# RWKV time mix: last state, output and group norm in two halves of the heads, values centred ahead, two weight splits moved; the skip term of the state-space layer summed in PSUM

### What is the reference?

```python
y = ssd_chunked(xg, dt.reshape(b, s, G, R), A.reshape(G, R), Bm..., Cm...)
y = y + ssd_D.reshape(G, R)[:, :, None] * xg          # the skip term
y = gated_rmsnorm(y.reshape(b, s, SSD_INNER), z, ssd_norm_w)   # starts with y * silu(z)
```

```python
def _rwkv7_step(state, inp):
    r_t, w_t, k_t, v_t, a_t, b_t = inp
    sa = jnp.einsum('bhvk,bhk->bhv', state, a_t)
    state = (state * w_t[:, :, None, :] + sa[..., None] * b_t[:, :, None, :]
             + v_t[..., None] * k_t[:, :, None, :])
    return state, jnp.einsum('bhvk,bhk->bhv', state, r_t)
...
_, ys = lax.scan(_rwkv7_step, state0, xs)              # y: one row of 64 for each token and head
mean = jnp.mean(y, axis=-1, keepdims=True)
var = jnp.mean(jnp.square(y - mean), axis=-1, keepdims=True)
y = ((y - mean) * lax.rsqrt(var + GN_EPS)).reshape(b, s, d) * ln_w + ln_b
bonus = jnp.sum(rh * kh * r_k, axis=-1, keepdims=True) * vh
return ((y + bonus.reshape(b, s, d)) * g) @ w_o
```

### What does the change do?

In the RWKV layer the value rows are centred on VectorE before the recurrence (GpSimd adds the mean back in the bonus term), so that both mean and centring steps of the group norm go. The last state (chunk 2), the output carried from it and the second tile's norm are made in two halves of 8 heads, interleaved with the last chunk maps. ScalarE rounds tile 0 of `rw_o` some levels earlier, which lets GpSimd start that tile's remainder earlier; the remainder of tile 2 moves from GpSimd to VectorE, behind the turn of the output. In the SSD layer ScalarE makes the skip term by four 64-column copies with a scale (before, VectorE made it for the first tile and GpSimd for the second), and TensorE adds it to the output in PSUM by a product with the identity; VectorE's additions go. The diff, without its tables of PSUM units:

```diff
@@ -562,6 +564,8 @@
         chunk_s = [ap.rearrange("p (h n) -> p h n", n=HD)
                    for ap in (buf(1)[:, D:D + 512], buf(1)[:, D + 512:2 * D], buf(8)[:, 0:512])]
 
+        v_mean = sml("dt", 32)
+
         def by64(c):
             return slice(CH * c, CH * c + CH)
 
@@ -679,13 +683,7 @@
                     x_dt(q + 1)
                 if q < 14:
                     decay_operand(q + 2)
-                if t == 0:
-                    continue
-                if q >= 2:
-                    pool.wait_ge(sem("ssd_y"), q - 1)
-                pool_step(pool.tensor_tensor(heads(y_part[:, q % 2, :]), heads(xs_tok[:, t, g * 256:(g + 1) * 256]),
-                                             row_heads(row1("D", HEADS), HD, g), ALU.mult), "ssd_skip")
-            pool.wait_ge(sem("ssd_y"), 16)
+            pool.wait_ge(sem("ssd_y"), GROUPS)
             full(pool, "sc_out", 7)
             all_read(pool, "ssd_out", 8)
             row(buf(7), a["ln1"]).then_inc(sem("ln_in"), 16)
@@ -777,11 +775,11 @@
             pool.wait_ge(sem("bonus"), 1)
             all_read(pool, "g2", 4)
             pool_step(pool.tensor_tensor(heads(buf(11)), heads(buf(10)), spread(sml("dec", 32), HD), ALU.mult))
+            pool_step(pool.tensor_tensor(heads(buf(11)), heads(buf(11)), spread(v_mean, HD), ALU.add))
             pool_step(pool.tensor_tensor(tok(buf(11)), tok(buf(11)), rows(buf(12)[:, D:2 * D], NT), ALU.add))
             pool_step(pool.tensor_tensor(tok(buf(11)), tok(buf(11)), g_tok, ALU.mult))
             pool_step(pool.tensor_tensor(g_tok, g_tok, rows(buf(12)[:, 0:D], NT), ALU.mult), "y_parts")
             rest_of_tiles("rw_o", 1)
-            rest_of_tiles("rw_o", 3, 2)
 
 
         @block.tensor
@@ -1217,9 +1215,11 @@
                 pe.wait_ge(sem("ssd_scores"), q + 1)
                 claim(pe, "ssd", 4 * q + 2)
                 for h in range(HPG):
-                    mm = pe.matmul(pb("ssd", 4 * q + 2)[:, h * HD:(h + 1) * HD], ssd_s[:, q % 2, h, :],
-                                   ssd_xdt[:, q % 2, h * HD:(h + 1) * HD], start=True, stop=True)
-                filled(mm, "ssd", 4 * q + 2)
+                    pe.matmul(pb("ssd", 4 * q + 2)[:, h * HD:(h + 1) * HD], ssd_s[:, q % 2, h, :],
+                              ssd_xdt[:, q % 2, h * HD:(h + 1) * HD], start=(h == 0), stop=False, skip_group_check=True)
+                pe.wait_ge(sem("ssd_skip"), q + 1)
+                filled(pe.matmul(pb("ssd", 4 * q + 2)[:, 0:256], ident, y_part[:, q % 2, :], start=False, stop=True,
+                                 skip_group_check=True), "ssd", 4 * q + 2)
                 if t == 0:
                     if q == 0:
                         all_read(pe, "BT", 2)
@@ -1500,48 +1500,53 @@
                 filled(head_products(unit("yq", q), lambda h, c: mq[q][by64(c), h, 3, :],
                                      lambda h, c: u_rw[by64(c), t, head_cols(q, h)]), "rk", rk("yq", q))
 
-            def chain(c):
+            def chain(c, half=None):
 
                 t, at = c // 2, by64(c % 2)
-                dst = unit("s", c)
-                for h in range(RW_H):
+                first, count, n = (0, 8, 0) if half is None else (4 * half, 4, half)
+                own = range(2 * first, 2 * (first + count))
+                dst = unit("s", c, n)
+                for h in own:
                     p, j, cols = h // 2, h % 2, slice(h * HD, (h + 1) * HD)
                     out = dst[by64(j), p * HD:(p + 1) * HD]
-                    pe.matmul(out, b_hat[at, t, cols], u_rw[at, t, cols], start=(p == 0), stop=False,
+                    pe.matmul(out, b_hat[at, t, cols], u_rw[at, t, cols], start=(p == first), stop=False,
                               skip_group_check=True)
                     mm = pe.matmul(out, k_hat[at, t, cols], v_rw[at, t, cols], start=False, stop=(c == 0),
                                    skip_group_check=True)
                 if c:
                     mm.then_inc(sem("rk_h"), 1)
-                    pe.wait_ge(sem("rk_h"), c)
-                    for q in (2 * t, 2 * t + 1):
+                    pe.wait_ge(sem("rk_h"), c + n)
+                    for q in (2 * t, 2 * t + 1) if half is None else (2 * t + half,):
                         was_read(pe, "rk", rk("g", q))
                     was_read(pe, "rk", rk("s", c - 1))
-                    for h in range(RW_H):
+                    for h in own:
                         p, j = h // 2, by64(h % 2)
                         mm = pe.matmul(dst[j, p * HD:(p + 1) * HD], chunk_g[j, c - 1, p, :], chunk_s[c - 1][j, p, :],
                                        start=False, stop=True, skip_group_check=True)
-                filled(mm, "rk", rk("s", c))
-
-            def carried_out(t):
-
-                for q in (2 * t, 2 * t + 1):
+                filled(mm, "rk", rk("s", c, n))
+
+            def carried_out(t, half=None):
+
+                for q in (2 * t, 2 * t + 1) if half is None else (2 * t + half,):
                     for n in range(1 + t):
                         was_read(pe, "rk", rk("q", q, n))
-                dst = [unit("y", t + 1, j) for j in range(2)]
+                own = range(8) if half is None else range(4 * half, 4 * half + 4)
+                n = 2 * half if half else 0
+                dst = [unit("y", t + 1, n + j) for j in range(2)]
                 for c in range(2 * t, 2 * t + 2):
                     if c == 0:
                         continue
-                    was_read(pe, "rk", rk("s", c - 1))
-                    for p in range(8):
+                    was_read(pe, "rk", rk("s", c - 1, half if half and c == 3 else 0))
+                    for p in own:
                         for j in range(2):
                             mm = pe.matmul(dst[j][by64(c % 2), p * HD:(p + 1) * HD], art[by64(j), p, 1, by64(c)],
                                            chunk_s[c - 1][by64(j), p, :], start=True, stop=True)
-                            if c == 2 * t + 1 and p == 7:
-                                filled(mm, "rk", rk("y", t + 1, j))
+                            if c == 2 * t + 1 and p == own[-1]:
+                                filled(mm, "rk", rk("y", t + 1, n + j))
 
             for q in range(2):
                 products(q)
+            pe.wait_ge(sem("v_centred"), 1)
             for q in range(2):
                 value_sums(q)
             for lv in range(6):
@@ -1568,10 +1573,12 @@
                     level(q, lv)
             for q in (2, 3):
                 solved(q)
-            for q in (2, 3):
-                chunk_maps(q)
-            chain(2)
-            carried_out(1)
+            chunk_maps(2)
+            chain(2, 0)
+            chunk_maps(3)
+            carried_out(1, 0)
+            chain(2, 1)
+            carried_out(1, 1)
             for i in range(4):
                 if i % 2 == 0:
                     pe.wait_ge(sem("rw_y"), i // 2 + 1)
@@ -1812,26 +1819,47 @@
             for t in range(NT):
                 full(act, "dec", t)
                 step.read(fn(sml("dec", HEADS, t * HEADS), pb("dec", t)[:, 0:HEADS], ACT.Exp), "dec", t)
+            def gated_rows(q):
+
+                if q < GROUPS:
+                    was_read(act, "ssd", 4 * q + 2)
+                else:
+                    act.wait_ge(sem("ssd_y"), q - GROUPS + 1)
+
+            def skip(q):
+
+                t, g = q // GROUPS, q % GROUPS
+                if q >= 2:
+                    full(act, "ssd", 4 * (q - 2) + 2)
+                for h in range(HPG):
+                    ins = fn(y_part[:, q % 2, h * HD:(h + 1) * HD],
+                             xs_tok[:, t, g * 256 + h * HD:g * 256 + (h + 1) * HD], ACT.Copy,
+                             scale=row1("D", HEADS)[:, g * HPG + h:g * HPG + h + 1])
+                ins.then_inc(sem("ssd_skip"), 1)
+
             def square(q):
 
-                act.wait_ge(sem("ssd_y"), q + 1)
+                gated_rows(q)
                 step(fn(square_out, y_q[:, q, :], ACT.Square, accum_out=sml("sq", 1, q)))
 
+            skip(0)
             for q in range(16):
                 full(act, "ssd", 4 * q + 1)
                 step.read(fn(ssd_e[:, q % 2, :], pb("ssd", 4 * q + 1), ACT.Exp), "ssd", 4 * q + 1)
+                if q < 15:
+                    skip(q + 1)
                 if 1 <= q <= 8:
                     full(act, "ssd", 4 * q - 1)
                     step.read(fn(ssd_state[:, q - 1, :], pb("ssd", 4 * q - 1)[:, 0:256], ACT.Copy), "ssd", 4 * q - 1)
                 if q == 11:
                     round_tile("sc_out", 2, turn=True)
                 if q == 13:
-                    act.wait_ge(sem("ssd_y"), GROUPS)
+                    was_read(act, "ssd", 4 * (GROUPS - 1) + 2)
                     fn(rbuf(5), buf(11), ACT.Copy).then_inc(sem("scv_hi"), 1)
                 if q >= 2:
                     square(q - 2)
             square(14)
-            act.wait_ge(sem("ssd_y"), 16)
+            gated_rows(15)
```

(112 more changed lines are left out.)

### What did one profiled run look like?

How to read it: one execution, slowest core, us unless ns; L and a number is a source line. 1 busy time by engine, 2 the same in 40 slices (tenths; PEclk the granted TensorE clock), 3 DMA queues, 4 the chain that set the end, 5 groups by cost and what they waited for, 6 DMA issues and landing times.

```text
span 1955.7 us, 29751 instructions
## 1 busy us (share of the span) xinstructions
PE 1774.3 (91%) x12406; PEld 1270.9 (65%) x12406; DVE 929.4 (48%) x1370; ACT 657.8 (34%) x886; POOL 506.5 (26%) x369
## 2 busy tenths in 40 slices
PE   5989998999869999999999589889997979969998
PEld 2889996696534444444444266678886749857887
DVE  4286625766721212122222665454447765665553
ACT  3454345342301111111111344344434353234442
POOL 0268887200133444454453100000000003200000
PEclk9999999899879999999999788889998989989999
DMA  8545551166699998979988532155553400023442
GB/s 352 184 155 178 193 187 51 57 226 235 243 425 423 417 385 326 395 296 421 358 330 348 203 114 101 65 189 193 193 193 139 163 22 25 4 87 135 183 179 104
DMA packets 64970, 414.41 MB, mean 212 GB/s; under 512 B 20612, under 2 KB 20628, under 8 KB 24528
## 3 DMA queue, kind: packets, MB, share of 16 engines
q0 software_dynamic: 37808, 218.05, 27.8%
q1 hardware_dynamic: 26624, 192.95, 26.7%
q10 hardware_dynamic: 416, 1.66, 0.2%
HBM read 550.99 MB, written 2.10 MB: 283 GB/s over the span
## 4 chain that ended last, share of the span: by engine, by line
PE 76%; DVE 11%; DMA 7%; issue 3%; ACT 3%; POOL 1%; DVEq 0%; POOLq 0%; ACTq 0%
PE ps L1066 12%; PE ps L807 10%; PE ps L808 10%; PE ps L809 10%; PE ps L1085 6%; PE ps L845 4%; PE ps L843 4%; PE ps L844 4%; PE ps L1099 3%; PE ps L1430 3%; PE ps L861 2%; PE ps L1052 1%; DMA ring<-in_moe_dn,arena 1%; DMA arena<-in_moe_dn,arena 1%; PE ps L1466 1%
## 5 line engine op out<-in xcount | busy, mean ns | idle before, releaser
L808 PE MATMUL ps<-ring_lo,arena_r 128*128 128x512 f32 x888 | 355.9, 401 | 0.0
L1066 PE MATMUL ps<-arena 128*32 128x512 f32 (+2 forms) x832 | 243.9, 601 | 6.6 <-DMA spare<-in_moe_gu,arena 3.5
L807 PE MATMUL ps<-arena_r 128*128 128x512 f32 x528 | 211.4, 400 | 9.2 <-DVE arena_r L2203 9.2
L845 PE MATMUL ps<-arena_r,ring_lo 128*128 128x256 f32 x768 | 218.0, 284 | 0.0
L809 PE MATMUL ps<-arena_r 128*128 128x512 f32 x528 | 207.6, 393 | 0.0
L1066 PE MATMUL ps<-ring,arena 128*32 128x512 f32 (+2 forms) x560 | 201.4, 600 | 2.9 <-DMA ring<-in_moe_gu,arena 0.7
L808 PEld LDWEIGHTS ps<-ring_lo,arena_r 128*128 128x128 f32 x888 | 171.7, 193 | 35.9
L2177 DVE TENSOR_TENSOR ring_lo<-ring,arena_r 128x2048 fp32r<-128x2048 f32 x66 | 150.8, 2292 | 77.3 <-ACT arena_r L1617 77.1
L1617 ACT ACTIVATE high<-ring 128x2048 fp32r<-128x2048 f32 x62 | 118.6, 1916 | 128.4 <-PE ps L843 67.6
L843 PE MATMUL ps<-arena_r,high 128*128 128x256 f32 x528 | 149.8, 284 | 3.0 <-DVE ring_lo L2177 1.4
L2553 DVE SCALAR_TENSOR_TENSOR arena<-ps,arena 128x256 f32<-128x256 f32 x38 | 18.4, 484 | 280.0 <-ACT arena L1741 280.0
(11 more groups left out here) (454 smaller groups left out, 3622.8 us busy)
## 6 DMA issues: line engine op xcount, KB each, us to landing
ring<-in_weights SPq DMA_DIRECT2D x183, 1024.0 KB, 4.8
arena<-in_ln POOLq DMA_DIRECT2D x2, 1024.0 KB, 7.6
arena<-in_lora POOLq DMA_DIRECT2D x1, 1152.0 KB, 5.5
arena<-in_x POOLq DMA_DIRECT2D x1, 1024.0 KB, 12.8
h_rows<-arena ACTq DMA_DIRECT2D x1, 1024.0 KB, 13.4
arena<-in_bands POOLq DMA_DIRECT2D x1, 1024.0 KB, 12.0
arena<-in_rw_kk_ka POOLq DMA_DIRECT2D x2, 512.0 KB, 7.6
arena<-in_rw_w0a POOLq DMA_DIRECT2D x1, 1024.0 KB, 4.7
```

Of the source, the lines that this page charges most:

```text
L807: head = pe.matmul(dst, hi, w, start=start, stop=False, skip_group_check=True)
L808: pe.matmul(dst, hi, rest, start=False, stop=False, skip_group_check=True)
L845: mm = pe.matmul(dst, rest, hi[:, k, :], start=False, stop=(k == count - 1))
L1066: mm = pe.matmul(pb("moe", mu("gu", i))[at, :], x_cols[:, k, at], gu_w[s % SETS][:, k * 512:(k + 1) * 512], start=(k == 0), stop=(k == KC ...
```

### What were the times without the change?

| what | before |
|---|---|
| time, median of 3 runs (lowest to highest) | 1955.96 us (1952.69 to 1961.37) |
| the profiled execution's own time / its span | 1957.46 us / 1955.7 us |
| TensorE matmul busy; weight load | 1774.3 us (91%); 1270.9 us (65%) |
| VectorE; ScalarE; GpSimd busy | 929.4; 657.8; 506.5 us |
| chain that ended last, by engine | PE 76%, DVE 11%, DMA 7%, issue 3%, ACT 3% |
| mean granted TensorE clock | 0.950 |
| SSD steps 7 to 15, start of one score product on VectorE to the next | 3.12 to 3.15 us |

### What was predicted before the run?

Where the change acts, VectorE's wait was taken to end last, not TensorE's; in the SSD TensorE takes over as the bound. Savings of 4.8 + 3.8 + 0 = 8.6 us gave 1947 us, range 1941 to 1953.

### Faster or slower?

Change in run time: -0.61%.

| what | before | after |
|---|---|---|
| time, median (lowest to highest of 5 runs each) | 1958.78 us (1952.69 to 1961.37) | 1944.92 us (1943.8 to 1948.49) |
| ratio after / before, 95% interval | | 0.9939 [0.9918, 0.9960] |
| the profiled execution's own time / its span | 1957.46 / 1955.7 us | 1944.92 / 1942.9 us |

The change makes the kernel 0.61% faster (0.40% to 0.82%). The medians are 13.9 us apart, the means of the five (1957.78 and 1945.81 us) 12.0. The page after: the span, then busy time by engine.

A forecast was written before the change was run, and what follows sets the result against it.

The forecast's parts named there:

- The middle (fourth level to chunk maps): Middle of the RWKV levels: remainder rounded earlier runs while VectorE reads PSUM, mean and centring go; about 4.8 us saved.
- The tail (chunk maps to turns): Behind the last product, until the output's turns: 11.88 us on VectorE become about 8.1, so 3.8 us saved.
- half of the squares moves under TensorE's work: RWKV tail: besides mean and centring (2.7 us), half the squares is hidden, against smaller instructions and one more root.
- Centring the values: In front of the RWKV recurrence: the 4.9 us it adds on VectorE lies where VectorE idles 6.86 us.
- The SSD (skip term on ScalarE and TensorE): SSD steps: VectorE loses 0.4 to 1.2 us of 3.15, TensorE becomes the bound at about 3.0; zero within 2 us.

### Why was the prediction right in its sum, and where its terms were off?

I forecast 1947 us, 1941 to 1953: 8.6 us saved, all of it in the RWKV layer, and nothing from the SSD. Measured were 1944.92 us and a ratio of 0.9939 [0.9918, 0.9960], about 12 us. Direction and range held; I had given a move within 0.5% the larger chance (0.53), and the measured 0.61% came out just beyond. In the traces 8.75 us can be followed, close to the 8.6, but this closeness is luck: one term was 1.4 us too small and another 1.2 us too large.

**Main cause.** The gain is the RWKV part: alone it measured 0.9941 [0.9920, 0.9963], the SSD part alone 0.9998 [0.9982, 1.0014]. In the traces 8.75 us went between the start of the fourth RWKV level and the turns of the output ahead of the projection (37.72 us before, 28.97 after, 28.87 with the RWKV part alone). By themselves they would be a ratio of 0.9955, which lies inside both intervals; whether there is more to the 12 us is not shown. They come in three pieces:

- 3.8 us by the place of GpSimd's 5 us weight remainder. Before, VectorE's squares of two SBUF operands stood beside it for 4.80 us instead of 1.21, and TensorE waited 4.29 us. With the early rounding alone undone, the way from the fourth level to the chunk maps was 3.81 us longer again; the kernel measured 0.9962 [0.9945, 0.9979], an interval that overlaps the whole change's.
- about 2.4 us in the same stretch by the mean and the centring that are no longer there. This is the rest: 16.77 us before less 14.41 us with the remainder late and the values centred. No run kept the mean and the centring and moved only the remainder, so this piece is argued and not shown.
- 2.6 us behind the chunk maps, by the same two steps for the second tile. With the halves undone and only the centring kept, that stretch took 18.23 us, against 20.95 before and 18.37 in the whole change.

On the first piece the Trainium skill, page "SBUF — State Buffer", section "Who interferes with whom", says that a VectorE instruction with two SBUF inputs contends with a GpSimd instruction that reads SBUF, that the first to start keeps the shared ports for its whole length, that a `tensor_scalar` can contend, and that a `tensor_reduce` does not on this chip. The traces agree at each point: before, the squares ended 1.08 us behind GpSimd's end (1696.90 against 1695.82 us); with the rounding put back the squares started first and were not delayed, the reduction kept its 1.21 us, and the 16-column scaling waited until GpSimd had ended (1692.44 against 1692.40 us).

**The middle (fourth level to chunk maps): forecast 4.8 us, measured 6.2.** I had reckoned that VectorE's squares no longer stand behind GpSimd's weight remainder, and that the mean and the centring go. The mechanism was right; its size was short by 1.4 us, because I counted the wait of TensorE and not its clock behind it. TensorE's waits fell from 4.71 us (0.42 and 4.29) to 0.86, which is 3.9 us. After 4.29 us of waiting the granted clock stood at 0.50, which is 1.2 GHz, in the next level, whose 32 products took 1.97 us, and at 0.74 in the solved quarters, which took 5.16 us; without that wait they took 1.15 and 3.95 us at 1.00, which is 2.4 GHz. That is another 2.0 us, which I had put at nothing. The Trainium skill, page "TensorE: Matmul & The Clock Gate", section "What's actually happening", names these two rates and says that activity lifts the throttle; these rows agree.

**The tail (chunk maps to turns): forecast 3.8 us, measured 2.6.** The step that failed is "half of the squares moves under TensorE's work", which was to give 1.1 us beyond the 2.7 us of the mean and the centring. With the tail undivided it was as short (18.23 against 18.37 us). Of the first half's squares and sums, 1.6 us, about 0.8 us ran under TensorE's last products; the other 0.8 us held up VectorE's read of the second half's output. And with halves TensorE's own products ended 0.7 us later (9.75 us behind the start of the chunk maps instead of 9.04), a cost that I had put at nothing. What the halves shorten behind that read, 1.4 us, they lose ahead of it (1.5 us).

**Centring the values: forecast free, and it was.** VectorE does the four new instructions between 1602.50 and 1607.55 us and still idles 1.77 us before the first products arrive at 1609.32 us, where it idled 6.86 us before (VectorE's first read of products, before and after):

```profile
1613.35 2.48 DVE L2796 TENSOR_TENSOR arena<-ps,cst 128x512 f32<-128x512 f32 x4 [6.86 <-PE ps L1413]
```
```profile
1609.32 2.48 DVE L2820 TENSOR_TENSOR arena<-ps,cst 128x512 f32<-128x512 f32 x4 [1.77 <-PE ps L1413]
```

The longer bonus term on GpSimd holds up two VectorE instructions (4.47 and 5.01 us instead of 0.78 and 1.98), at a time when TensorE has other work. From that first read to the fourth level 74.7 to 77.5 us passed in the traces with centred values, and 74.8 to 76.5 in those without.

**The SSD (skip term on ScalarE and TensorE): forecast zero within 2 us, measured −0.02% [−0.18%, +0.14%] alone.** The reasons mostly held: VectorE is relieved, TensorE becomes the bound (a step without the identity product took 2.49 us, with it 2.84), and ScalarE's two long copies stop the chain for 1.02 and 0.54 us. The step was 2.84 us and not 3.0, up to 0.3 us less than before. From the first step's products to the last step's this gave only 1.4 us (45.87 us against 47.25 with the old steps), as those two stops and one of 0.43 us ahead of the last step took 2.0 us back and three of the old steps were short already (2.6 to 2.7 us). The first products came 0.7 us later and the part behind the steps took 0.2 us more, so that 0.5 us is left for the stretch. The one pair of traces had said 5.45 us, and I believed it until the parts were timed (the stretch runs from the layer's first copies to the remainders of its output): with the old steps and only the RWKV part changed, the stretch took 92.63 us with a clock of 1.00 behind the last step, where the kernel before had shown 97.60 us with 0.57 there.

What stays open: why the clock stood at 0.57 there in one execution and at 1.00 in another of the same steps; TensorE's wait ahead of the last step was the same in both (1.57 and 1.58 us). The two traces' spans differ by 12.8 us, of which the 8.75 us are the change; 5.45 us more appeared in the SSD and 2.8 us went again between it and the fourth level, where in the attention the granted clock was 0.82 before (1200 to 1240 us) and 0.76 after (1193.5 to 1235.6 us); the rest, 1.4 us, lies ahead of the SSD and behind the turns. No run isolates the second weight split that moved (tile 2, from GpSimd to VectorE behind the turns). From the turns to the first norm statistics behind them 16.9 to 17.9 us passed in the three traces with the old RWKV part, 17.6 with this move and the undivided tail, and 18.1 to 18.8 in the four with this move and the halves.

### What carries over to other kernels?

When a VectorE instruction takes four times its usual time, look for a GpSimd instruction on SBUF that began before it and ends shortly before it does, and move that one to a time when VectorE reads PSUM; this gave 3.8 us for moving one instruction of another engine. Ask first whether the chain passes there: two other VectorE instructions, held to 4.47 and 5.01 us in the same way, cost nothing. Work moved "under" another engine is hidden only if it does not stand ahead of something on its own engine that the chain needs: read the order on the busy engine, not the idle time of the other. Before a difference between two traces is booked to a change, look at the granted clock of that stretch in a run where its code is the same.

### What did the runs show of the hardware that was not expected?

A 16-column scaling took 2.44 us instead of 0.17 beside GpSimd's 5.52 us instruction, and ended 0.04 us behind it: size is no protection. A wait of 4.29 us on TensorE cost more than itself, since the products behind it ran at 0.50 and then 0.74 and took 2.0 us more. And identical SSD steps were followed by a granted clock of 0.57 in one execution and 1.00 in another, and the stretch with them took 97.60 us and 92.63 us: a difference of 5 us that no code explains.
